# Experts: the first expert's gathered operand is split after two weight slots instead of four, on ScalarE and on VectorE

## The diff under test

On ScalarE and on VectorE, `gathered(0)` is now called after the first `FIRST` slots of `moe_order` (gate 0 and up 0), and the other two (gate 1 and up 1) follow it. `FIRST, BEFORE = 2, 4` stood in the kernel already. No instruction is added or removed; the loads, their order and TensorE's program stay as they were.

```diff
@@ ScalarE @@
-                for x in moe_order[:BEFORE]:
+                for x in moe_order[:FIRST]:
                     moe_hi(*x)
                 gathered(0)
+                for x in moe_order[FIRST:BEFORE]:
+                    moe_hi(*x)
                 for q in range(QN):
                     e, j = divmod(q, MOE_STEPS)
                     act.wait_ge(S["moe_gu"], steps0 + (QN + q + 1))
@@ VectorE @@
                 choose(0)
-                for x in moe_order[:BEFORE]:
+                for x in moe_order[:FIRST]:
                     moe_lo(*x)
                 gathered(0)
+                for x in moe_order[FIRST:BEFORE]:
+                    moe_lo(*x)
                 for q in range(QN):
                     e, j = divmod(q, MOE_STEPS)
                     hidden(q)
```

## The computation

```python
D_MODEL, SEQ, N_EXPERTS, TOP_K, D_EXPERT = 1024, 256, 8, 2, 3584

def moe_swiglu(t, router, w_gate, w_up, w_down):
    logits = (t @ router).astype(jnp.float32)
    top_logits, top_idx = lax.top_k(logits, TOP_K)
    gates = jax.nn.softmax(top_logits, axis=-1)
    combine = jnp.sum(jax.nn.one_hot(top_idx, N_EXPERTS, dtype=jnp.float32) * gates[..., None], axis=1)
    out = jnp.zeros_like(t)
    for e in range(N_EXPERTS):
        out = out + combine[:, e:e + 1].astype(t.dtype) * swiglu(t, w_gate[e], w_up[e], w_down[e])
    return out
```

## The kernel as it stood

| | |
|---|---|
| time, median of 3 runs | 2049.44 us (2048.76 to 2050.23) |
| the profiled execution: its own time | 2047.08 us |
| its span in the trace | 2045.3 us |
| TensorE busy | 1889.2 us (92%) |
| VectorE busy | 1450.4 us (71%) |
| ScalarE busy | 1134.9 us (55%) |
| share of TensorE in the chain that ended last | 86% |
| mean granted TensorE clock | 0.96 of full speed |
| HBM read | 464.58 MB, 228 GB/s over the span |

### Profiler output for the unedited kernel

One profiled execution on the slowest core, in us unless ns is written; L12 is line 12 of the kernel. 1 busy time (PEld: TensorE's weight loads), 2 busy tenths in 40 slices (PEclk: granted clock), 3 DMA queues, 4 the chain that ended last, 5 costly groups with the idle time before them and its releaser, 6 DMA issues.

```text
span 2045.3 us, 27906 instructions
## 1 busy us (share of the span) xinstructions
PE 1889.2 (92%) x11190; PEld 1646.9 (81%) x11190; DVE 1450.4 (71%) x1458; ACT 1134.9 (55%) x1180; POOL 36.7 (2%) x84
## 2 busy tenths in 40 slices
PE   5979989997978599999999999999999997898997
PEld 4958879997867578888888888888888885888987
DVE  3777654555354488988989888888898985485484
ACT  4531233333344366767767677676767774554552
POOL 0010000000002000000000000000000000010010
PEclk9989989999989799999999999999999998899999
DMA  7200034553320388988989898898988895333331
GB/s 289 104 0 1 1 124 165 186 186 144 139 88 1 144 327 336 371 361 340 356 346 372 319 375 360 341 360 339 371 350 343 363 369 207 124 117 131 124 124 42
DMA packets 63775, 467.43 MB, mean 229 GB/s; under 512 B 7200, under 2 KB 7328, under 8 KB 7328
## 3 DMA queue, kind: packets, MB, share of 16 engines
q1 hardware_dynamic: 63648, 465.66, 58.3%
HBM read 464.58 MB, written 1.05 MB: 228 GB/s over the span
## 4 chain that ended last, share of the span: by engine, by line
PE 86%; DVE 8%; ACT 3%; issue 2%; DMA 1%; POOL 0%; SPq 0%; DVEq 0%; ACTq 0%
PE bank L511 83%; PE bank L521 2%; DVE split_ring L1692 1%; DMA weight_ring<-w_dram 1%; DVE squares L1678 1%; ACT arena L1214 1%; ACT split_ring L1214 1%; DVE ycat L1676 1%; ACT L1214 1%; DVE arena L1730 0%; DVE arena L1731 0%; ACT squares L1214 0%; DVE arena L1709 0%; DVE operand_low L1699 0%; DVE moe_pair_low L2165 0%
## 5 line engine op out<-in xcount | busy, mean ns | idle before, releaser
L2165 DVE TENSOR_TENSOR moe_pair_low<-weight_ring,moe_pair_high 128x2048 fp32r<-128x2048 f32 x225 | 507.4, 2287 | 15.8 <-ACT moe_pair_high L1214 15.0
L1214 ACT ACTIVATE moe_pair_high<-weight_ring 128x2048 fp32r<-128x2048 f32 x225 | 426.5, 1916 | 39.9 <-DMA weight_ring<-w_dram 38.4
L1214 ACT ACTIVATE arena<-bank 128x256 f32<-128x256 f32 (+5 forms) x250 | 114.6, 465 | 509.8 <-PE bank L511 480.8
L511 PE MATMUL bank<-operand_high,split_ring 128*128 128x256 f32 x1728 | 372.9, 288 | 14.8 <-DVE operand_low L1699 13.7
L511 PE MATMUL bank<-moe_pair_high,operand_high 128*128 128x512 f32 x896 | 353.8, 395 | 8.8 <-DVE operand_low L2172 7.8
L511 PE MATMUL bank<-moe_pair_high,operand_low 128*128 128x512 f32 x896 | 352.3, 393 | 0.0
L511 PE MATMUL bank<-moe_pair_low,operand_high 128*128 128x512 f32 x896 | 350.1, 391 | 0.0
L511 PEld LDWEIGHTS bank<-operand_high,split_ring 128*128 128x128 f32 x1728 | 293.3, 195 | 17.7 <-issue 15.8
L511 PEld LDWEIGHTS bank<-moe_pair_high,operand_high 128*128 128x128 f32 x896 | 168.7, 188 | 44.6 <-issue 7.9
L511 PEld LDWEIGHTS bank<-moe_pair_high,operand_low 128*128 128x128 f32 x896 | 168.5, 188 | 38.2
L511 PEld LDWEIGHTS bank<-moe_pair_low,operand_high 128*128 128x128 f32 x896 | 168.8, 188 | 36.6
(11 more groups left out here) (287 smaller groups left out, 3022.1 us busy)
## 6 DMA issues: line engine op xcount, KB each, us to landing
weight_ring<-w_dram SPq DMA_DIRECT2D x381, 1024.0 KB, 6.9
arena<-w_dram SPq DMA_DIRECT2D x55, 1024.0 KB, 4.8
constants<-const_dram SPq DMA_DIRECT2D x1, 3124.0 KB, 18.2
parameters<-param_dram SPq DMA_DIRECT2D x1, 2896.5 KB, 24.7
hT<-x_dram SPq DMA_DIRECT2D x1, 1024.0 KB, 4.8
out_dram<-squares SPq DMA_DIRECT2D x1, 1024.0 KB, 3.9
constants<-const_dram SPq DMA_DIRECT2D x1, 128.0 KB, 4.6
parameters<-param_dram SPq DMA_DIRECT2D x1, 54.5 KB, 4.6
```

The source lines that it names most:

```text
L511: return pe.matmul(out, lhsT, rhs, start=start, stop=stop, skip_group_check=True)
L1214: return act.activation(out, in_, f, **kw)
L2165: tt(low_, raw_, high_.bitcast(F32), ALU.subtract).then_inc(moe_split, 1)
```

## Forecast, written ahead of the run

The prediction took VectorE to bound the experts' start, with four weight slots ahead of the operand's low halves. Sum: 2049.44 - 4.35 (earlier start) - 0.15 (clock) = 2044.9 us, range 2042.6 to 2046.2.

## Timing with the edit

New time over old: 0.9969, so close to no change.

| | before | after |
|---|---|---|
| time, median of 12 runs each | 2048.16 us (2041.51 to 2050.23) | 2041.22 us (2038.44 to 2043.07) |
| ratio after / before | | 0.9969, 95% interval 0.996 to 0.9979 |
| the profiled execution: its own time | 2047.08 us | 2038.44 us |
| its span | 2045.3 us | 2036.7 us |
| gather's first matmul to step 0's first (differences of the rows) | 12.99 us | 8.53 us |

By the ratio the gain is 6.3 us of 2048 us, with an interval of 4.3 to 8.2 us; the two medians lie 6.94 us apart. The forecast was 2044.9 us, in a range of 2042.6 to 2046.2 us: the direction was right, the gain too small.

What follows compares the result with a forecast made beforehand.

Steps and rivals of the forecast that it cites:

- The low part comes two slots earlier, and step 0 starts 4.35 us sooner: At the experts' start: low halves done at 707.62 us, TensorE begins near 707.8 instead of 712.15 us, 4.35 us earlier.
- Step 1 doesn't wait, and step 2's wait moves along: Gate 1 and up 1 split by 712.1 us, before step 0 ends at 715.2; step 2 still begins 6.79 us after that end.
- The experts behind it carry the shift unchanged: Behind step 2: TensorE is busy for all of 240.00 us at DMA share 0.89, so everything shifts by the gain.
- The clock: At step 0: idle only 3.4 us, TensorE may keep 2.4 GHz, saving up to 1.6 us; mostly the same slow start expected.
- The level it started from: Whole kernel: the time before the change, 2049.44 us, from which the forecast subtracted its gains.
- The strongest way to miss: At step 2: weights land no sooner, TensorE waits for them, no gain, about 2049.4 us; chance of within 0.2% was 0.31.

## Looking back

### Why the forecast had the path right, the clock wrong and the gain too small

The main cause of the measured 6.3 us (4.3 to 8.2): the first expert's step 0, TensorE's first 24 matmuls on its weights, begins 4.46 us earlier, because two weight slots (2.24 us of VectorE each) no longer stand ahead of the operand's low part, and it runs 1.68 us shorter, because TensorE's idle time in front of it shrank from 7.76 to 2.98 us and its clock didn't fall. Together they are the 6.13 us by which the trace from the gather's first matmul to step 2's is shorter (27.23 to 21.10 us). Each of these figures is read from one trace of each kernel.

- **The low part comes two slots earlier, and step 0 starts 4.35 us sooner.** Right: 4.46 us (12.99 to 8.53 us behind the gather's first matmul). With three slots ahead instead of two it was 10.74 us, so each slot counts 2.2 us by itself. Both engines had to be reordered: with VectorE's order alone step 0 began at 11.13 us, since ScalarE's high part came late; with ScalarE's alone at 14.34 us, later than before. The Trainium skill, Perfetto Trace Analysis, section Optimization Strategies, says to optimize the engines that block the critical path when the matmul engine stands idle and waits for them; the trace agrees, with VectorE in that place first and ScalarE right behind it: with VectorE's order alone VectorE stood 2.51 us for ScalarE's high part.
- **Step 1 doesn't wait, and step 2's wait moves along.** Right: step 2 stood 1.02 us for its slot's low part in both kernels.
- **The experts behind it carry the shift unchanged.** Right as far as the rows show: TensorE was busy for all 240.00 us of the stretch from 760 to 1000 us before and after, the DMA share was 0.89 and 0.90, and behind step 2 the trace was 1.5 us shorter after the change, so nothing was given back.
- **The clock: "mostly the same slow start", 0.15 us put down for it, up to 1.6 us held possible.** This is the step that failed: the term was worth 1.68 us, as step 0 took 5.77 us, not 7.45. The 0.15 us came from no row, though the forecast itself had the idle time fall to 3.4 us (2.98 us measured, 7.76 before). The rows of the kernel before could have told it: TensorE stopped at 704.39 us, the clock was still 1.00 at 708 us and 0.50 from 709 us, and the new start, forecast at 707.8 us, lay ahead of that fall. With the old order and TensorE's gap filled by 36 matmuls that nobody needs, step 0 took 5.73 us at a clock of 1.00 and step 2 began 1.37 us sooner than before (1.72 us, less the 0.35 us by which step 0 began later). That separates the clock from the order, by the trace: the runs' gain of 1.4 us has an interval that holds zero. With gaps of 5.52, 5.92 and 8.78 us the clock did fall, and step 0 took 8.50, 8.30 and 7.14 us.
- On that clock the Trainium skill, TensorE: Matmul & The Clock Gate, section What's actually happening, says that "the default state is throttled, and activity releases the throttle". The traces agree: the clock was 0.50 in the first matmuls of the gather, 1.00 by its end, and 0.50 again at step 0 wherever TensorE had stood for 5.52 us or more; through the 2.98 us of the changed kernel it stayed at 1.00.
- **The level it started from.** 2049.44 us was the median of three runs; over 12 it was 2048.16 us.
- **The strongest way to miss, that step 2 would wait for its weights,** didn't come: step 2's wait was VectorE's 1.02 us in both, with no load in it.

The miss of 3.7 us (2044.9 against 2041.22) adds up as 1.3 us of the level, 1.5 us of clock (1.68 less 0.15), 0.1 us of the slots, and 0.8 us (6.94 us between the medians less 6.13) that no row places and that is smaller than the interval. With the clock's 1.68 us in it the sum would have been 2049.44 - 4.35 - 1.68 = 2043.4 us, inside the range of 2042.6 to 2046.2 us; that the measured 2041.22 us lies below the range takes the level and the unplaced part as well.

What stays open: how often in other executions the clock falls at this place. The trace of the change is that of its fastest execution (2038.44 us), and one trace of each kernel shows one course of the clock. With three weight slots instead of two ahead of the operand the trace shows 1.2 us gained and the timing 4.7 us (2.9 to 6.6). With 12 idle matmuls put into the changed kernel's 2.98 us gap the trace shows no further gain, and the timing leaves room for one (0.7 us between the medians, 2.9 us by the ratios).

### What to carry to other kernels

Where an engine works off its program in order, put an item that TensorE waits for ahead of the work that TensorE needs only later, and look whether it has to be moved on every engine of its chain: here VectorE's order alone brought step 0 forward by 1.86 us, ScalarE's alone put it back by 1.35 us, and both together brought it forward by 4.46 us. When a stall of TensorE is shortened, look in the trace of the kernel before for the moment at which the clock fell: if the new start lies ahead of it, as here, count what the slow stretch behind the stall had cost (1.68 us here) as a likely part of the gain.

### What was not expected of the hardware

- The clock fell late and returned at uneven times: in the kernel before and in the three other orders where it fell (three slots ahead, VectorE's order alone, ScalarE's order alone) that was 4.5 to 4.9 us after TensorE's last gather matmul, and step 0 then took between 7.14 and 8.50 us against 5.77 at full clock. The slow stretch thus cost 1.4 to 2.7 us. The Trainium skill, TensorE: Matmul & The Clock Gate, section What's actually happening, reports that one kernel showed 6, 11 or 14 slow matmuls from run to run, counted at its start; here the unevenness is that between four kernels, with one trace of each.
- Executions of one and the same kernel differ by more than this change is worth, and the mean granted clock with them: 31 runs of the kernel before took from 2040.11 us at a clock of 0.964 up to 2050.72 us at 0.958, and the 12 of the change from 2038.44 us at 0.964 up to 2043.07 us at 0.959. Which stretches make up that difference isn't shown.
- A float32 matmul of 128 columns makes two instructions in the trace: 36 of them stand as 72 (104 with the gather's 32) and took about 8 us at a clock of 1.00.
